# The gather of block b + 3 is issued ahead of the write of block b's results

### What does this kernel compute?

```python
def hier_moe(h, w_group, b_group, w_router, b_router, w1, w3, w2):
    ...
    gates = jnp.sum(jax.nn.one_hot(eid, MOE_EXPERTS, dtype=jnp.float32) * w[..., None], axis=1)
    out = jnp.zeros(h.shape, jnp.float32)
    for e in range(MOE_EXPERTS):
        hid = jax.nn.silu(h @ w1[e]) * (h @ w3[e])
        out = out + gates[:, e:e + 1] * (hid @ w2[e]).astype(jnp.float32)
    return out.astype(h.dtype)
```

### What does the change do?

GpSimd's program issues a fourth gather ahead of the first scatter, and in the loop the gather of block b + 3 stands where that of block b + 2 stood, ahead of the scatter of block b. The loop is one turn shorter, and one more scatter stands behind it. What each gather and scatter waits for by semaphore is unchanged, and so are all other engines.

```diff
             gather(1)
             hold(sem("hg_tr"), 2)
             gather(2)
+            hold(sem("hg_tr"), 3)
+            gather(3)
             scatter(0)
-            with pool.Fori(1, nblk - 2) as b:
-                hold(sem("hg_tr"), b + 2)
-                gather(b + 2)
+            with pool.Fori(1, nblk - 3) as b:
+                hold(sem("hg_tr"), b + 3)
+                gather(b + 3)
                 scatter(b)
+            scatter(nblk - 3)
             scatter(nblk - 2)
             scatter(nblk - 1)
```

### Where does the old version spend its time?

One profiled execution on the slowest core, in us unless ns is written; L12 is line 12 of the kernel. 1 busy time (PEld: TensorE's weight loads), 2 busy tenths in 40 slices (PEclk: granted clock), 3 DMA queues, 4 the chain that ended last, 5 costly groups with the idle time before them and its releaser, 6 DMA issues.

```text
span 1239.2 us, 11806 instructions
## 1 busy us (share of the span) xinstructions
PE 978.0 (79%) x3837; PEld 471.6 (38%) x3837; DVE 429.1 (35%) x1093; ACT 248.4 (20%) x527; POOL 150.2 (12%) x385
## 2 busy tenths in 40 slices
PE   4789998877999889974978787878787867676780
PEld 2355554644454443462433333333233323232320
DVE  3356747645767651352112111212111111111115
ACT  4311002033445541110101010101010101010102
POOL 3110100110000000000011111111212121211112
PEclk9999999878889999965989898889888887878795
DMA  9841211230514800043897888787888887878735
GB/s 315 319 119 60 35 68 68 39 102 1 214 58 179 196 1 17 34 153 145 337 361 304 343 310 326 295 344 301 316 327 314 322 334 286 339 289 344 290 138 208
DMA packets 60916, 264.84 MB, mean 214 GB/s; under 512 B 11208, under 2 KB 13568, under 8 KB 41936
## 3 DMA queue, kind: packets, MB, share of 16 engines
q1 hardware_dynamic: 48256, 246.04, 52.2%
q0 software_dynamic: 12448, 18.27, 5.7%
q10 hardware_dynamic: 176, 0.05, 0.0%
HBM read 266.18 MB, written 22.26 MB: 233 GB/s over the span
## 4 chain that ended last, share of the span: by engine, by line
issue 43%; PE 35%; DVE 7%; POOL 5%; DMA 5%; ACT 3%; POOLq 1%; SPq 0%; ACTq 0%; DVEq 0%
PE PS L705 10%; PE PS L938 4%; PE PS L840 3%; DMA BIG<-in_w_mod 3%; POOL S5R L562 2%; POOL held L553 2%; PE PS L615 2%; PE PS L863 2%; PE PS L664 2%; DMA S5R<-xh_d,gidx 1%; PE PS L851 1%; PE PS L1010 1%; DVE sml L1718 1%; PE PS L868 1%; PE PS L773 1%
## 5 line engine op out<-in xcount | busy, mean ns | idle before, releaser
L1007 PE MATMUL PS<-BIG,S5R 128*64 128x512 f32 x768 | 170.1, 595 | 0.8 <-ACT S5R L1281 0.8
L992 PE MATMUL PS<-CST,S5R 128*128 128x128 f32 x248 | 53.0, 383 | 143.2 <-DMA S5R<-xh_d,gidx 143.2
L705 PE MATMUL PS<-BIG 128*128 128x512 f32 (+2 forms) x352 | 142.8, 564 | 3.2 <-DVE BIG L1445 3.2
L1027 PE MATMUL PS<-BIG,S5R 128*64 128x512 f32 x384 | 111.7, 735 | 1.2 <-DVE S5R L2015 1.2
L992 PEld LDWEIGHTS PS<-CST,S5R 128*128 128x128 f32 x248 | 43.8, 212 | 167.1 <-DMA S5R<-xh_d,gidx 163.7
L1997 DVE TENSOR_SCALAR S5R<-PS,fcp 128x128 f32<-128x128 f32 x124 | 42.3, 403 | 168.5 <-PE PS L992 168.5
L1010 PE MATMUL PS<-BIG,S5R 128*128 128x512 f32 x224 | 99.0, 601 | 1.6 <-ACT S5R L1281 1.6
L705 PEld LDWEIGHTS PS<-BIG 128*128 128x128 f32 x352 | 66.4, 197 | 70.6 <-issue 67.0
L1007 PEld LDWEIGHTS PS<-BIG,S5R 128*64 128x64 f32 x768 | 53.2, 137 | 100.7 <-issue 99.8
L1281 ACT ACTIVATE S5R<-PS,fcp 128x128 f32<-128x128 f32 x124 | 46.8, 458 | 196.3 <-PE PS L992 196.3
L553 POOL TENSOR_TENSOR held<-held 1x1 f32<-1x1 f32 x147 | 26.9, 183 | 468.0 <-DVE S5R L2015 249.9
(11 more groups left out here) (424 smaller groups left out, 1099.3 us busy)
## 6 DMA issues: line engine op xcount, KB each, us to landing
BIG<-in_moe_w SPq DMA_DIRECT2D x124, 1024.0 KB, 9.2
BIG<-in_moe_w SPq DMA_DIRECT2D x31, 2048.0 KB, 8.8
BIG<-in_w_mod SPq DMA_DIRECT2D x12, 2048.0 KB, 9.0
BIG<-in_w_in SPq DMA_DIRECT2D x3, 2048.0 KB, 12.4
QKV<-in_x SPq DMA_DIRECT2D x8, 512.0 KB, 13.9
BIG<-in_w_out SPq DMA_DIRECT2D x2, 2048.0 KB, 13.5
BIG<-pair_d SPq DMA_DIRECT2D x8, 512.0 KB, 6.4
S5R<-k_d POOLq DMA_DIRECT2D x16, 128.0 KB, 5.8
```

What stands on the lines that cost most here:

```text
L705: ins = mm(dst[:, c0:width], hT[:, k, tok], wslot(n, width)[:, k, c0:width], start=(k == 0), stop=(k == KD - 1))
L992: ins = tr(bank(k // 4, P, (k % 4) * P), hg.rearrange("p (q k) -> p k q", k=KD)[:, k, :], ident)
L1007: ins = mm(PS[r, 1024:1536].rearrange("p (m h) -> p m h", m=2), hgT[:, k, 0:64], w13(side)[:, :, k, 256 * m:256 * m + 256], start=(k == 0) ...
L1027: ins = mm(PS[64 * n:64 * n + 64, 2560:3072], hidT[:, k % 2, 64 * (k // 2):64 * (k // 2) + 64], w2s(side)[:, k, 512 * n:512 * (n + 1)], st ...
```

### What were the times without the change?

| | |
|---|---|
| time, median of 3 | 1240.85 us |
| profiled execution, its own time | 1241.04 us |
| its span in the trace | 1239.2 us |
| busy: TensorE matmuls | 978.0 us (79%) |
| busy: VectorE / ScalarE / GpSimd | 429.1 / 248.4 / 150.2 us |
| DMA over the whole span | 264.84 MB, mean 214 GB/s |
| first and last gather of a block start at | 569.6 and 1178.8 us |

### What was predicted before the run?

The prediction took TensorE's waits for gathered rows to bound the expert blocks, with weights as the next limit. A gain of 3 us in each of 27 steps, 81 us, taken as 78, gave 1163 us, range 1132 to 1192 us.

### What happened to the run time?

The kernel now needs 8.6% less time.

The changed kernel takes 1132.92 us, the median of four runs (1127.71 to 1137.78), beside 1239.49 us for the kernel before (also four runs). The ratio is 0.9142, with a 95% interval of 0.9077 to 0.9207: 106.6 us less. The profiled execution took 1137.73 us, its span is 1135.9 us.

What follows compares the result with a forecast made beforehand.

Steps and rivals of the forecast that it cites:

- What bounded the kernel: In the expert blocks TensorE waits for gathered rows, 21 waits, 127.4 us in 560 us; the gather went out behind the scatter.
- When the rows would arrive: In the half-block step shown, the turn ends at 944.92 us, rows land near 954.7 us, TensorE wants them near 957 us.
- The narrow margin of some 2 us: In the half-block step shown, rows there near 954.7 us and wanted near 957 us, after down, turn and half-block up.
- The new limit: In the expert blocks weights set the pace: at least 17.1 us a step, 17.7 us estimated; TensorE alone about 15 us.
- The size: Over the expert blocks, 3 us gained in each of 27 steps, 81 us, with 78 us taken for the ends.
- the sum behind the new limit: Weight loading per step: 0.826 x 20.7 = 17.1 us as floor, 17.7 us estimated with the DMA about 97% busy.
- The ends: At the ends of the 27 expert-block steps, part of the gain is lost: 78 us taken in place of 81.
- The other side: Weight DMAs slow each other when overlapping more, TensorE waits for weights instead, time stays near 1240 us; within 1%: 0.05.

### Why was the prediction right, and where it fell short?

**What bounded the kernel.** It was forecast that in the expert blocks TensorE waits for the gathered rows, and that the order of GpSimd's program makes it wait: right. The main cause of the gain is that the gather no longer stands behind the whole scatter of an earlier block, its wait for that block's results included. TensorE's waits for rows fell from 143.2 us (24 waits) to 12.3 us (2 waits, of which that for the first block is 11.8 us). The cause has two parts, which the runs separate: with the gather behind the wait for the results but ahead of the scatter's own issue the kernel took 1176.89 us, 61.8 us less than before, and TensorE still waited 73.8 us for rows behind the first block; with the gather ahead of that wait as well, but behind everything else in the scatter, it took 1134.34 us, the same as the full change. The forecast spoke of both as one.

**When the rows would arrive.** The step was worked out as: the gather starts some 1.4 us behind the turn, lands 8.3 us later, and is there before TensorE wants it. The gathers start 1.2 us behind the turn in the step shown and land in 8.2 us, and no wait for rows is left from 620 to 1080 us. The reading of when TensorE wants them does not fit the step it was taken from: it let a half block's up product of about 7 us follow, with the rows there near 954.7 us (its terms add up to 954.6) and wanted near 957 us, while the next block of that step is a full one:

```profile
949.88 13.90 PE L1010 MATMUL PS<-BIG,S5R 128*128 128x512 f32 x32
```

The rows had until about 963.8 us there. The narrow margin of some 2 us belongs to two half blocks in a row; steps of that kind had no wait for rows either.

**The new limit.** It was forecast that the weights would then set the pace: right from about 740 us on, and shown by one cut in both kernels. Leaving out 1 MB of the 6 MB of each block's weights changed the kernel before from 1238.71 to 1236.01 us, no change that can be measured, and the changed kernel from 1132.92 to 1068.79 us. From 620 to 740 us the limit was TensorE itself: it was busy for all 120 us and did 458 matmuls with and without that megabyte. The forecast left it some room, about 15 us of its own in each step, but the rows it named give 16.0 us (560 less 127.4 us, over 27 steps); in the changed kernel its matmuls were busy for 15.3 us a block (413.32 us over 27).

**The size.** A gain of 78 us was forecast (1163 us) and 106.6 us measured; the time lies at the very edge of the range that was given, 1132 to 1192 us. That it lies inside is luck: two of the four runs, 1127.71 and 1128.11 us, are below it. The step that failed is the sum behind the new limit. It bounded a step by 17.1 us, the DMA's busy share of the old step, and then took 17.7 us, with the DMA 97% busy, as an estimate that no row supported. The DMA engines were in fact busy for the whole stretch, 1.00 at 390 GB/s, and the step is 17.0 us: 27 steps of 3.7 us in place of 3.0, 100 us and not 81. The ends were mis-sized as well: 3 us were taken off for them, whereas 30 steps, not 27, became shorter, 104.7 us from the first scatter to the last.

**The other side.** The strongest way to no gain, a weight stream that slows itself as its transfers overlap more, did not come: in the same 460 us it moved 320 GB/s before and 390 GB/s after. A transfer of 1 MB takes longer to land, 12.6 us in place of 9.2 us, but that is the time in a queue that is never empty. The Trainium skill, in "HBM Reference", section "Specifications (TRN2)", puts a core that streams alone at about 425 GB/s, bounded by its DMA engines, and its share beside a busy neighbour at about 358 GB/s. Here 390 GB/s over 460 us, and 414 GB/s from 620 to 700 us, lie between the two: the first midway, the second nearer to 425 GB/s.

**What the forecast left out.** TensorE lost time to its waits twice, since it also ran slower behind them: its granted clock from 620 to 1080 us rose from 0.88 to 0.97 of full speed as the waits went, and the turn of the rows was busy for 35.9 us where it was busy for 53.0 us, 17 us less for the same 248 matmuls. What the clock was worth in time is not shown: no run changed it alone.

### What carries over to other kernels?

An engine that issues both a prefetch and a write-back in program order passes every wait of the write-back on to the prefetch: look at what stands ahead of an issue, not only at the issue's own condition. Where the prefetch's own buffer is free earlier, put it first; here the issue's place alone gave 62 us and the write-back's wait another 43 us. To size the gain, find the next limit, and take its floor seriously: the DMA engines, with the next weights always waiting, were busy for all of 460 us, and their busy share in the old step, times its length, was 17.1 us, with a new step of 17.0 us. Look for a second limit beside it: here TensorE set the pace for the first 120 us of that stretch.

### What was not expected of the hardware?

- The gathers' time to landing hardly followed the load of the DMA engines: a median of 8.5 us at a DMA share of 0.83, 8.2 us at 1.00, and 8.9 us at 0.71, all from 620 to 1080 us (the kernel before, the changed one, and the kernel before with 1 MB of each block's weights left out). Their place beside the scatter may count as well: issued right ahead of the scatter and not behind it, the gather landed in 7.8 us, and the scatter's time was 9.4 us, from 7.2 us before and 8.3 us in the changed kernel. That the two slow each other is not shown. The Trainium skill, in "DMA: Bandwidth & Descriptors", section "SWDGE vs HWDGE vs iDMA", says that GpSimd's DMAs and those of SyncE feed different queues inside each DMA engine, which takes them in turn. The trace agrees for the gathers, in that the weights took longer to land (12.6 us for 1 MB, from 9.2 us) and the gathers did not; the scatters, GpSimd's too, took 8.3 us, from 7.2 us.
- At a DMA share of about 1.00 throughout (1.02 to 0.98), the rate fell from 414 GB/s (620 to 700 us) to 371 GB/s (1000 to 1080 us) in the changed kernel. No run tells why, and it stays open.
